# Attention queries of the own tile as three passes of split weights, by token, then transposed

**Profile.** The page is one execution under the profiler, slowest core; times in us unless marked ns, Lnnn a source line. Parts: engine busy times, 40 slices in busy tenths (PEclk is TensorE's granted clock), DMA queues, the critical chain, the costliest instruction groups (busy, mean ns, idle before and its releaser), DMA issues.

```text
span 1217.0 us, 14903 instructions; the slowest of 8 cores (1195.8 to 1217.0 us)
## 1 busy us (share of the span) xinstructions
PE 1174.1 (96%) x5860; PEld 969.4 (80%) x5860; DVE 743.7 (61%) x1171; ACT 426.4 (35%) x715; POOL 151.0 (12%) x141
## 2 busy tenths in 40 slices
PE   6999999999999999999999988999989998999997
PEld 6988888888888888888888877688876875788885
DVE  5556656565656565656565659667792343447786
ACT  3544232323232313131413133357224331245662
POOL 2220101000000101010101018502111000000000
PEclk8999999999999999999999999999999999988887
DMA  7732120202020212121212130011177324999980
GB/s 210 243 115 78 35 78 27 78 26 80 24 87 20 85 28 76 36 70 35 70 35 69 35 106 22 27 45 60 35 236 257 138 71 120 321 298 312 258 279 18
DMA packets 91365, 129.19 MB, mean 106 GB/s; under 512 B 5152, under 2 KB 66208, under 8 KB 91168
## 3 DMA queue, kind: packets, MB, share of 16 engines
q1 hardware_dynamic: 89632, 126.15, 34.1%
q10 hardware_dynamic: 1664, 2.10, 0.5%
HBM read 125.61 MB, written 2.62 MB: 105 GB/s over the span
## 4 chain that ended last, share of the span: by engine, by line
PE 90%; DVE 6%; DMA 2%; ACT 2%; issue 1%; ACTq 0%; POOL 0%; SPq 0%; DVEq 0%
PE PS L797 11%; PE PS L800 11%; PE PS L799 11%; PE PS L723 9%; PE PS L725 9%; PE PS L724 9%; PE PS L1029 3%; PE PS L1277 3%; PE PS L1278 3%; PE PS L1279 3%; PE PS L948 3%; PE PS L943 1%; PE PS L1245 1%; PE PS L1220 1%; DMA RING<-in_w_in 1%; PE PS L848 1%
## 5 line engine op out<-in xcount | busy, mean ns | idle before, releaser
L797 PE MATMUL PS<-XBh,UH 128*128 128x512 f32 x616 | 240.0, 390 | 1.2 <-DVE UL L2023 1.2
L800 PE MATMUL PS<-XBh,UL 128*128 128x512 f32 x616 | 239.7, 389 | 0.0
L799 PE MATMUL PS<-XBl,UH 128*128 128x512 f32 x616 | 239.7, 389 | 0.0
L723 PE MATMUL PS<-UH,HH 128*128 128x512 f32 x352 | 137.7, 391 | 6.5 <-DVE UL L2023 3.3
L725 PE MATMUL PS<-UH,HL 128*128 128x512 f32 x352 | 137.0, 389 | 0.0
L724 PE MATMUL PS<-UL,HH 128*128 128x512 f32 x352 | 137.0, 389 | 0.0
L797 PEld LDWEIGHTS PS<-XBh,UH 128*128 128x128 f32 x616 | 115.6, 188 | 26.2 <-DVE UL L2023 2.2
L800 PEld LDWEIGHTS PS<-XBh,UL 128*128 128x128 f32 x616 | 115.6, 188 | 24.1
L799 PEld LDWEIGHTS PS<-XBl,UH 128*128 128x128 f32 x616 | 115.6, 188 | 23.9
L1806 POOL TENSOR_TENSOR HL<-HF,HH 128x512 fp32r<-128x512 f32 x44 | 56.9, 1293 | 598.0 <-ACT HH L1444 598.0
L2036 DVE TENSOR_TENSOR X<-X,PS 128x512 f32<-128x512 f32 x144 | 97.3, 686 | 50.2 <-PE PS L725 48.4
(11 more groups left out here) (304 smaller groups left out, 2027.5 us busy)
## 6 DMA issues: line engine op xcount, KB each, us to landing
RING<-in_w_in SPq DMA_DIRECT2D x6, 2048.0 KB, 17.9
GR<-in_ffn_w_gate SPq DMA_DIRECT2D x22, 512.0 KB, 4.0
GR<-in_ffn_w_up SPq DMA_DIRECT2D x22, 512.0 KB, 3.9
UF<-in_ffn_w_down SPq DMA_DIRECT2D x44, 256.0 KB, 2.6
RING<-in_ffn_w_gate SPq DMA_DIRECT2D x11, 1024.0 KB, 14.5
RING<-in_ffn_w_up SPq DMA_DIRECT2D x11, 1024.0 KB, 14.1
RING<-in_ffn_w_down SPq DMA_DIRECT2D x5, 2048.0 KB, 15.6
KW<-in_xa_wk SPq DMA_DIRECT2D x4, 1024.0 KB, 9.7
```

What stands on the lines that cost most here:

```text
L723: mm(out, lh, rh, start=(i == 0), stop=False)
L797: mm(out, UH[u][:, k, :], XBh[operand][:, k, :], start=(opens and k == 0), stop=False, skip_group_check=True)
L799: mm(out, UH[u][:, k, :], XBl[operand][:, k, :], start=False, stop=False, skip_group_check=True)
L800: last = mm(out, UL[u][:, k, :], XBh[operand][:, k, :], start=False, stop=(k == 3), skip_group_check=True)
```

**Timings so far.**

| what | value |
| --- | --- |
| time, median of 3 | 1216.73 us (1216.69 to 1260.49) |
| profiled execution, its own time | 1218.84 us |
| its span, slowest core (core 1) | 1217.0 us |
| TensorE busy, core 1 | 1174.1 us (96%) |
| VectorE, ScalarE busy, core 1 | 743.7 us (61%), 426.4 us (35%) |
| DMA share, 1081 to 1094 us | 1.00 (309 GB/s) |
| rounding of one half block on ScalarE (128x2048) | 1.9 us |
| its subtraction on VectorE | 2.3 us |
| copy of a transposed 128x512 half out of PSUM | 0.6 us |

**Computes.**

```python
def reference(x, mem, ...):
    x = layernorm(ALPHA * x + 0.5 * swiglu(x, ffn1...))          # D = 1024, D_FF = 2816
    x = layernorm(ALPHA * x + hybrid_mixer(x, ...))              # chunked delta rule, pool branch, @ w_mix_out
    m = layernorm(mem)                                           # 256 memory tokens
    x = layernorm(ALPHA * x + cross_attention(x, m, wq, wk, wv, wo))
    return layernorm(ALPHA * x + 0.5 * swiglu(x, ffn2...))

def cross_attention(h, m, wq, wk, wv, wo):                       # 4 heads of 256
    q = h @ wq                                                   # 1024 x 1024: the product that is changed
    s = (q @ k.T) * 256 ** -0.5                                  # k = m @ wk, by head
    o = softmax(s) @ v                                           # v = m @ wv
    return o @ wo
```

**Change tried.** The queries are computed by token. The transposed activations are kept as a rounded part `XT2h` and a rest `XT2l`. The four half blocks of `wq` are rounded by ScalarE into `QHI` while the mixer's product still runs, and VectorE makes the rests in place. TensorE does three passes with 512 weight columns moving, 48 products in place of 128. The result is copied out with the scale (`QTOK`), transposed by TensorE in 8 products of 128 columns (`turn`), and copied out again (`QXT`). The second block of `wq` is loaded ahead of the norm's gain and bias. `block_half`, `block_hi` and `block_lo` count four more halves. The rounding of the first half of the second `wo` block moves on ScalarE from before the queries' copy to after the exponentials, and on VectorE to after the probabilities.

```diff
@@ -453,6 +454,10 @@
 
         WHI = [[nc.alloc_sbuf_tensor_at(f"WHI{i}{s}", [P, 2048], F32R, offset=o) for s, o in enumerate(where)]
                for i, where in enumerate(((small[0], small[4]), (place["GATES"], place["QXT"])))]
+        QHI = WHI[0] + [WHI[1][0], nc.alloc_sbuf_tensor_at("QHI11", [P, 2048], F32R, offset=place["PROBS"])]
+        XT2h = at("XT2h", [P, KD, P], F32R, "XT2")
+        XT2l = at("XT2l", [P, KD, P], F32R, "GATED")
+        QTOK = at("QTOK", [P, 2, 512], F32, "MERGED")
         NEGMAX = at("NEGMAX", [P, HEADS], F32, "QF")
         RSUM = at("RSUM", [P, HEADS], F32, "QF", 32)
         RINV = at("RINV", [P, HEADS], F32, "QF", 64)
@@ -528,9 +533,9 @@
             BLOCK_DONE[B_GATE + i] = ("fill_ready", F[f"gate{i}"] + 1)
         for n in range(2):
             BLOCK_DONE[B_MIX + n] = ("mix_ready", n + 1)
-            BLOCK_DONE[B_Q + n] = ("q_ready", n + 1)
+            BLOCK_DONE[B_Q + n] = ("block_half", 2 * n + 2)
         for i in range(len(SPLIT_BLOCKS)):
-            BLOCK_DONE[B_SPLIT + i] = ("block_half", 2 * i + 2)
+            BLOCK_DONE[B_SPLIT + i] = ("block_half", Q_HALVES + 2 * i + 2)
 
         LN_BASE = {"mem": 0, "ln1": MT}
         XT_BASE = {"mem": 0, "x": 2 * MT, "ln1": 2 * MT + 28}
@@ -689,8 +694,9 @@
             for b in range(B_P, B_Q + 1):
                 load_block(b)
             sp.wait_ge(sem("o_intra"), 1)
+            load_block(B_Q + 1)
             load_norm(2, NORM2, a["ln2_g"], a["ln2_b"])
-            for b in range(B_Q + 1, B_SPLIT + 2):
+            for b in range(B_Q + 2, B_SPLIT + 2):
                 load_block(b)
             sp.wait_ge(sem("oT_ps"), 1)
             load_norm(3, NORM3, a["ln3_g"], a["ln3_b"])
@@ -1237,14 +1243,22 @@
 
 
             for n in range(2):
-                block_arrived(B_Q + n)
-                for c in range(4):
-                    for k in range(KD):
-                        if n == 0 and c == 0 and k % 4 == 0:
-                            pe.wait_ge(sem("x2_t"), k // 4 + 1)
-                        last = mm(PS[:, n, c * P:(c + 1) * P], block_view(B_Q + n, KD)[:, k, c * P:(c + 1) * P],
-                                  XT2[:, k, :], start=(k == 0), stop=(k == KD - 1))
-                last.then_inc(sem("q_ready"), 1)
+                for half in range(2):
+                    pe.wait_ge(sem("block_lo"), 2 * n + half + 1)
+                    hi = QHI[2 * n + half][:, :].rearrange("p (k n) -> p k n", k=4)
+                    lo = RING_R[BUF[B_Q + n]][:, half * 2048:(half + 1) * 2048].rearrange("p (k n) -> p k n", k=4)
+                    if n == 0:
+                        pe.wait_ge(sem("x2_t"), half + 1)
+                    for k in range(4):
+                        mm(PS[:, n, :], XT2h[:, 4 * half + k, :], hi[:, k, :], start=(half == 0 and k == 0), stop=False)
+                        mm(PS[:, n, :], XT2h[:, 4 * half + k, :], lo[:, k, :], start=False, stop=False)
+                    if n == 0:
+                        pe.wait_ge(sem("x2_lo"), half + 1)
+                    for k in range(4):
+                        last = mm(PS[:, n, :], XT2l[:, 4 * half + k, :], hi[:, k, :], start=False,
+                                  stop=(half == 1 and k == 3))
+                    last.then_inc(sem("block_half"), 1)
+            turn(QTOK[:, :, :].rearrange("p n f -> p (n f)"), lambda i: pe.wait_ge(sem("q_tok"), i + 1), 2, "q_t_ps")
             block_arrived(B_KV)
             mem_keys = RING[BUF[B_KV]][:, 0:2048].rearrange("p (c n) -> p c n", n=N_MEM)
             mem_values = RING[BUF[B_KV]][:, 2048:4096].rearrange("p (m n) -> p m n", m=MT)
...
@@ -1731,7 +1745,18 @@
                        scale=scale).then_inc(sem(name), 1)
 
             turned_out(MT_, 2, "merged_t_ps", "merged_t")
-            turned_out(XT2, 2, "x2_t_ps", "x2_t")
+
+            def query_hi(n):
+                act.wait_ge(block_in[BUF[B_Q + n]], ARRIVED[B_Q + n])
+                for half in range(2):
+                    if n or half:
+                        act.wait_ge(sem("merged"), 2)
+                    op(QHI[2 * n + half][:, :], RING[BUF[B_Q + n]][:, half * 2048:(half + 1) * 2048], ACT.Copy)\
+                        .then_inc(sem("block_hi"), 1)
+
+            query_hi(0)
+            query_hi(1)
+            turned_out(XT2h, 2, "x2_t_ps", "x2_t")
 
             def block_hi(i, halves=(0, 1)):
 
@@ -1740,17 +1765,22 @@
                 b = B_SPLIT + i
                 act.wait_ge(block_in[BUF[b]], ARRIVED[b])
                 for s in halves:
-                    if i >= 2:
-                        act.wait_ge(sem("block_half"), 2 * (i - 2) + s + 1)
+                    act.wait_ge(sem("block_half"), Q_HALVES + 2 * (i - 2) + s + 1)
                     n = half_size(i, s)
                     if n == 0:
                         continue
                     op(WHI[i % 2][s][:, 0:n], RING[BUF[b]][:, s * 2048:s * 2048 + n], ACT.Copy)\
                         .then_inc(sem("block_hi"), 1)
 
-            block_hi(0)
-            block_hi(1, halves=(0,))
-            turned_out(QXT, 0, "q_ready", "q_t", XD ** -0.5)
+            def query_out(n):
+                act.wait_ge(sem("block_half"), 2 * n + 2)
+                op(QTOK[:, n, :], PS[:, n, :], ACT.Copy, scale=XD ** -0.5).then_inc(sem("q_tok"), 1)
+
+            block_hi(0, halves=(0,))
+            query_out(0)
+            block_hi(0, halves=(1,))
+            query_out(1)
+            turned_out(QXT, 2, "q_t_ps", "q_t")
             probs = PROBS[:, :, :].rearrange("p (h m) t -> p h (m t)", h=HEADS)
             for h in range(HEADS):
                 if h % 2 == 0:
@@ -1759,6 +1789,7 @@
                           bias=NEGMAX[:, h:h + 1], accum_out=RSUM[:, h:h + 1])
                 if h % 2:
                     last.then_inc(sem("exped"), 1)
+            block_hi(1, halves=(0,))
             turned_out(PT, 2, "probs_t_ps", "probs_t")
             turned_out(OXTh, 0, "attended", "attended_t")
             block_hi(1, halves=(1,))
...
@@ -2429,6 +2460,16 @@
                 v.tensor_tensor(flat(MERGED, n), flat(GATED, n), POOL_OUT[:, n * 512:(n + 1) * 512], ALU.add)\
                     .then_inc(sem("merged"), 1)
 
+            def query_lo(i):
+                n, half = divmod(i, 2)
+                dve.wait_ge(sem("block_hi"), i + 1)
+                r = slice(half * 2048, (half + 1) * 2048)
+                v.tensor_tensor(RING_R[BUF[B_Q + n]][:, r], RING[BUF[B_Q + n]][:, r], QHI[i][:, :].bitcast(F32),
+                                ALU.subtract).then_inc(sem("block_lo"), 1)
+
+            query_lo(0)
+            query_lo(1)
+
             def residual_norm(i, bank, ready, count, norm, loaded, between=None):
 
                 halves = [X7[:, n * 512:(n + 1) * 512] for n in range(2)]
@@ -2451,7 +2492,13 @@
                     v.scalar_tensor_tensor(halves[n], halves[n], RSTD[:, i:i + 1], norm[1][:, n * 512:(n + 1) * 512],
                                            ALU.mult, ALU.add).then_inc(sem("norm_done"), 1)
 
-            residual_norm(0, 4, "mix_ready", lambda n: n + 1, NORM2, norm_in[2])
+            residual_norm(0, 4, "mix_ready", lambda n: n + 1, NORM2, norm_in[2], lambda: query_lo(2))
+            for i in range(2):
+                dve.wait_ge(sem("x2_t"), i + 1)
+                ks = slice(4 * i, 4 * i + 4)
+                v.tensor_tensor(XT2l[:, ks, :], PS[:, 2 + i, :].rearrange("p (k t) -> p k t", k=4),
+                                XT2h[:, ks, :].bitcast(F32), ALU.subtract).then_inc(sem("x2_lo"), 1)
+            query_lo(3)
 
             def block_lo(i, halves=(0, 1)):
 
@@ -2461,13 +2508,12 @@
                 for s in halves:
                     n = half_size(i, s)
                     if n:
-                        dve.wait_ge(sem("block_hi"), 2 * i + s + 1)
+                        dve.wait_ge(sem("block_hi"), Q_HALVES + 2 * i + s + 1)
                         r = slice(s * 2048, s * 2048 + n)
                         v.tensor_tensor(RING_R[buf][:, r], RING[buf][:, r], WHI[i % 2][s][:, 0:n].bitcast(F32),
                                         ALU.subtract).then_inc(sem("block_lo"), 1)
 
             block_lo(0)
-            block_lo(1, halves=(0,))
...
@@ -2483,13 +2529,14 @@
                 v.tensor_tensor(probs[:, two, :], probs[:, two, :],
                                 RINV[:, two].unsqueeze(2).broadcast_to([P, 2, N_MEM]), ALU.mult).then_inc(sem("probs"), 1)
 
+            block_lo(1, halves=(0,))
             for i in range(2):
                 dve.wait_ge(sem("attended_t"), i + 1)
                 ks = slice(4 * i, 4 * i + 4)
                 v.tensor_tensor(OXTl[:, ks, :], PS[:, i, :].rearrange("p (k t) -> p k t", k=4),
```

More of the change, by code:

```diff
@@ L180 @@
 N_BLOCKS = B_SPLIT + len(SPLIT_BLOCKS)
+Q_HALVES = 4
 SPLIT_HALVES = 2 * len(SPLIT_BLOCKS) - PAIRS % 2
@@ L1268, in split_half @@
             def split_half(i, s):
-                pe.wait_ge(sem("block_lo"), 2 * i + s + 1)
+                pe.wait_ge(sem("block_lo"), Q_HALVES + 2 * i + s + 1)
```

(4 more changed lines are left out.)

**Effect.** New time over old: 0.9883, so faster.

The changed kernel's undisturbed executions took 1201.41 and 1203.55 us, those of the kernel before 1216.73, 1216.69 and 1215.84 us: ratio 0.9883, interval 0.9841 to 0.9926. Executions in which one die ran over 1% longer than the other at a lower clock are left out of this ratio on both sides: three of the changed kernel (1230.63, 1359.71 and 1359.74 us) and two of the kernel before (1260.49 and 1354.38 us). The traced execution of the changed kernel took 1201.41 us; the measured time became 1.2% shorter.

The account below looks back on a forecast made before the run. TensorE was taken to bound the tail without a break; 1053.3 + 148.0 - 1.5 gave near 1200 us if the clock held, about 1215 if it fell. Forecast 1201 us, range 1195 to 1217.

Parts of the forecast that it names:

- the case in which the change keeps the clock from falling in the tail: Tail on core 1: the change removes the cause of the clock's fall, ending near 1200 us; held slightly likelier.
- The sum: Core 1's end: query start 1053.3, plus core 7's 148.0 us at kept clock, less 1.5, near 1200 us.
- The step that failed: Queries in the tail: weight loads keeping the load path full (4.74 of 5.00 us) go with core 1's fall to 0.81.
- the dense products between 200 and 800 us: Earlier products with loads 81% busy, said never to have caused the clock's fall.
- The product's own gain: Queries to scores in the tail: scores 2.5 to 4 us earlier, about 1 us given back, net 1.5 to 3 us less.
- The new ones, with copy and transposes: Query products: 48 new ones take 10.6 to 12.4 us, with copies and transposes about 1.4 us behind them.
- The price of moving the rounding behind the exponentials: Between scores and output product: 1.9 us of rounding ahead of the probabilities' copy gives about 1 us back.
- Transfers: DMA in the tail: share already 1.00, so little is left to gain below about 1200 us.

Follow-up runs that it names:

- the plain fp32 form by token: Kernel before with queries by token, 512 weight columns, then transposed, plain fp32, nothing split; median 1269.7 us, kernel before 1266.5 us.

**Why the prediction was right in its time and wrong in its reason.**

**The time.** 1201 us was forecast for the case in which the change keeps the clock from falling in the tail, and the undisturbed executions took 1201.41 and 1203.55 us. The sum held within 1.4 us: a core that kept its clock before needed 148.0 us from its first query product to its end, one that lost it 163.7, and core 1 of the changed kernel, for which the sum gives 146.5 (148.0 less 1.5), needed 147.9 (1197.5 - 1049.6). A low clock costs 15.7 us by these spans, enough for all of the 14 us measured. That the time came out was luck, since the change isn't what kept the clock.

**The step that failed** is the one that made the change the reason: that the fp32 products of 128 columns, which keep the weight-load path full, bring the clock to 0.81. The main cause of the measured difference is a stretch at 0.81 in the tail of the kernel before, seen on six cores in its traced execution, which no core of the two executions of the changed kernel had (mean clocks of 0.993 to 0.998); and such stretches come with either product. The evidence is this. Two later executions of the unchanged old kernel, without such a stretch, took 1204.92 and 1207.14 us. With the old products put into the changed kernel, a core ran all 128 records of them and the whole tail at clock 1.00, and another execution took 1204.86 us. The changed kernel itself had four cores at a mean clock of 0.97, from a stretch at 0.81 between 760 and 917 us, and took 1224.57 us. Putting 128 more such products into the changed kernel left the mean clock where it was (0.979 against 0.981 with 72 more fp32r products), and in its trace the clock rose from 0.81 to 1.00 while they ran.

The trace of the kernel before spoke against this step already. Cores 6 and 7 ran the same products, 14.53 us each with the load path full, at clock 1.00. On the other six the clock fell between 1058 and 1060 us of each core's own time, though their queries had begun at 1048.2 to 1053.3 us: the fall kept to a time and not to a place in the products. The prediction also leaned on the dense products between 200 and 800 us, which had not brought the clock down in its trace. In later executions the clock stood at 0.81 from about 760 to 917 us and from about 55 to 213 us, so in part within just that range.

The Trainium skill ("TensorE: Matmul & The Clock Gate", section "Seeing it yourself") describes a peak-current limit that takes a whole die to 13/16 of full speed. The level agrees with the 0.81 of the traces. The extent doesn't: in the kernel before cores 4 and 5 fell and cores 6 and 7, of the same die, kept 0.993 and 0.996; the measurement decides. In two later executions of that kernel all four cores of one die did have mean clocks of 0.81 to 0.82.

Why the undisturbed executions of the kernel before in the first comparison all took 1216 to 1217 us, as with such a stretch, and neither of the changed kernel's had one, stays open. Chance isn't excluded. In one further execution of the changed kernel there, cores 2 and 3 had mean clocks of 0.972 and 0.973 and spans of 1208.9 and 1211.6 us. In a later comparison, side by side, five of seven executions of the kernel before had a core under 0.99, four of four of the changed kernel and five of six with the old products in the changed kernel.

**The product's own gain** was forecast as 1.5 to 3 us, from scores 2.5 to 4 us earlier less about 1 us. Scores came 1.94 us earlier on a core at full clock (12.43 us from the first query product in place of 14.37). The forecast had set the new products at either clock against the 16.18 us of a core whose clock fell half-way, and so was too large: at full clock the old ones took 14.53 us. The new ones, with copy and transposes, took 12.43 us, within the 12.0 to 13.8 us of the forecast. (They are 48 products in place of 64, not of 128: each fp32 product stands in the trace as two records. The forecast used the 16.18 us as a whole, so its sum doesn't hang on the count.) The price of moving the rounding behind the exponentials was right: the way from scores to output product grew from 10.36 to 11.41 us, as the copy of the probabilities waits for 1.91 us of rounding. The net is 0.89 us in the trace of one core; the medians of cores that kept their clock differ by 1.8 us (1198.4 and 1196.6), part of which can be a slightly higher clock, in another comparison by 1.4 us. So the change by itself is worth about 1 us, at most 2, of 1200.

**Transfers** were said to leave little below 1200 us. With 2 MB fewer weights to load the changed kernel got 0.9 us shorter and the old one 1.2 us, at a tail clock below 1.00. On core 6, which kept its clock in both traces, transfers did take the gain: from the first query product to its end it needed 148.0 us before and 147.7 after, as TensorE's waits for split weights grew from 2.6 to 4.8 us and ScalarE's waits for the transfers of the up weights from 7.5 to 10.6 us. On core 7 the waits for split weights went from 3.5 us to none. That transfers bound the undisturbed tail in general is not shown.

**What to carry to other kernels.**

Before a lower clock is put down to a line of the kernel, look at every core and at several executions: cores with the same program that kept their clock are the control, and a stretch that lies elsewhere in the next execution isn't the line's doing. Judge a change of a few microseconds by the same core at the same clock, from one landmark to the next, not by the slowest core of an execution. When work is moved off one wait in an engine's order, look what copy now stands behind it: 1.9 us of rounding cost 1.05 of the 1.94 us that the products gave. When a step of a forecast is a time in which the clock changed, look for a core that ran it at one clock.

**What was not expected of the hardware.**

The low clock comes in stretches with a sharp level, 0.81, on some cores and not on others, and those traced at full length were alike: from about 760 to 917 us on cores 0, 1, 4 and 5 of the changed kernel, from about 55 to 213 us on cores 0 and 1 with the old products in it, each some 158 us, and in the kernel before from 1058 to 1060 us to the end on six cores. The cores fell within 2 us of each other, wherever they were in the program. In the kernel before, core 1 and then core 4, of which core 4 had begun its queries at 1048.2 us and core 1 at 1053.3 (window, length, busy time of TensorE, of its weight loads, VectorE, ScalarE and GpSimd, clock, DMA share, GB/s):

```profile
1058.00:1059.00 1.00, 1.00 (x11) 1.00 (x11) 1.00 (x2) 0.00 (x0) 0.00 (x0) 1.00 1.05 229
1059.00:1060.00 1.00, 1.00 (x11) 1.00 (x10) 1.00 (x1) 0.00 (x0) 0.00 (x0) 0.85 0.82 131
...
1058.00:1059.00 1.00, 1.00 (x12) 1.00 (x11) 0.00 (x0) 0.00 (x0) 0.00 (x0) 1.00 0.80 225
1059.00:1060.00 1.00, 1.00 (x10) 1.00 (x9) 0.00 (x0) 0.00 (x0) 0.00 (x0) 0.82 0.80 276
```

One of them costs a core 16 to 21 us: 163.7 against 148.0 us in the kernel before, and cores with a mean clock near 0.97 had median spans of 1216.6 us (before, 6) and 1217.9 us (changed, 8), against 1198.4 and 1196.6 at 0.99 or more. What starts them no run here shows. In other comparisons the low clock came otherwise, in shorter steps, as between 1062 and 1072 us with the 128 or 72 extra products.

An fp32 product stands in the trace as two records. The 128 extra ones showed as 256, and took 30.5 us:

```profile
L1264 PE MATMUL PS<-XT2h,RING 128*128 128x128 f32 x256 | 30.5, 285 | 0.0
```

So the 128 records of the old queries were 64 products of 0.23 us, and the plain fp32 form by token is 32 records. Reading the count as products made the additional work of the run with the extra products twice what was meant. Nearly all of it, 29.9 us, stood in the spans of the die with the better clock (about 0.98): median 1237.6 us against 1207.7 of the kernel before. The 72 extra fp32r products of the control run, which held TensorE for about 17 us, made these spans 13.5 us longer (1221.2 us). Set against the kernel before, which lacks the 1 to 2 us of the change, TensorE's time in the tail is paid for nearly in full.
